# Two kinds of fp32 copies moved from ScalarE to VectorE in a stick-breaking attention layer

## The chip, the cores and the metric

One core of a Trainium2 chip runs the whole kernel in one launch. The metric is device time in microseconds, from single executions; a profile of one execution stands beside it. The profile calls TensorE PE (its weight loads PEld), VectorE DVE, ScalarE ACT, GpSimd POOL and SyncE SP.

## The reference

One pre-norm residual layer of depth 1 over x of 1 x 1024 x 1024 float32, with 16 heads of width 64. Only the first mixer is in use:

```python
h = rmsnorm(x, norm_g)
q, k, v, gate = split(h @ w_in, 4)            # w_in: 1024 x 4096
z = (q @ k.T) * 64 ** -0.5                    # per head
log_beta = log_sigmoid(z)
log_1m = where(key < query, log_beta - z, 0)
after = reverse_cumsum(log_1m) - log_1m
a = where(key < query, exp(log_beta + after), 0)
y = ((a @ v) * silu(gate)) @ w_out            # w_out: 1024 x 1024
out = rmsnorm(x + y, final_g)
```

## The kernel before, in words

**Precision.** Matrix products run on float32r operands. To keep fp32 accuracy, an operand is split in two: a high part, which is a copy into a float32r tile, and a low part, which is the original minus the high part. A product then has two or three matmuls. The low part of a tile can only be formed when its high part has been written.

**Pairs and slots.** The 16 heads are worked on in 8 pairs (p = 0 to 7), each in 16 slots (s = 0 to 15): slot s scores query block s % 8 of head s // 8 of the pair. `over_pairs` (L339) writes out the slots of the first and last pair and loops over the others. Every engine has its own function `slot(p, par, s)`, which fixes the order of its instructions by hand; semaphores join the engines. The width of a slot's block is 128 x (s % 8 + 1), so slots 7 and 15 are the widest, 1024.

A slot's attention work: TensorE computes scores z (L582). ScalarE takes two sigmoids of it: rest = sigmoid(-z) (L810) and beta = sigmoid(z) into a_group (L812). VectorE masks the diagonal of rest (L1018) and runs a multiplying scan over it (L1020). GpSimd masks the diagonal of beta (L1119) and multiplies beta by the scanned rest (L1122). TensorE transposes the result 128 x 128 at a time into t_ps (L645); at s = 4, 8, 12 and 0 of the next pair, the first such transpose waits for all blocks of a group of four or eight slots, so at 8 and 0 for the widest block. ScalarE copies t_ps to the high part aT (L795), VectorE forms the low part (L1001), and one slot later TensorE multiplies both with v into o_ps (L633).

**The projection beside it.** In the same slots TensorE projects k, v, q and gate of the next pair (L487), 12 matmuls of 512 columns a slot: k in slots 0 to 3, v in 4 to 7, q in 8 to 11, gate in 12 to 15, two halves of 512 tokens each. So in each even slot the bank proj_ps is full, and ScalarE copies it to `stage` (L720, in `to_stage`). Slots 2 and 4 take k, 6 and 8 take v, 10 and 12 take q, 14 and 0 the gate. For k and q, the rows of `stage` are then split into q_of or k_of in the tile `arena`, one head at a time (64 partitions each): the high parts by `heads_hi`, the low parts by `heads_lo` (L939). The low parts release the swaps of k on SP's queue (L370) and the scores of the next pair. v is transposed on TensorE (L496, in slots 6 and 8) and split by L713 and L946.

**Weights.** SP's queue loads w_raw for the unit after next in half units (L360), each when GpSimd has finished with the buffer (w_ready). The split into `w_split` stands at the end of slots 1, 2, 5, 6, 9, 10, 13 and 14 of pairs 0 to 6: high part by ScalarE (L747, `split_hi_w` of ScalarE), low part by GpSimd (`lo_w`, L1095), which waits for the high part and stands on GpSimd behind the product L1122 of the same slot. `w_split` is a ring of two units.

**Prologue.** Before the first slot, VectorE does the same two copies itself: `split_hi_w` of VectorE (L852) for the first four units of weights and `heads_hi` (L928) with `heads_lo` for the first pair. In the last pair the weights of w_out are split by ScalarE and VectorE, and in the tail by VectorE (high part, L970) and GpSimd (low part, L315).

**Order on each engine in a slot.** ScalarE: stage copy (L720), head copies (L740), gate (L777), o_ps (L787), high parts of t_ps (L795), o_split (L801), the two sigmoids, v's high part (L713), the weight copy (L747). VectorE: low parts of the heads (L939), gate (L983), o_ps (L991), low parts of t_ps (L1001), o_split (L1007), mask, scan, v's low part (L946). GpSimd: output gating (L1107, slots 1 and 5), mask, product, low part of the weights (L1095).

Of the kernel before, what the change touches and what calls it, by code (L numbers as in the profile page):

```python
# [17 lines left out]
ACT = mybir.ActivationFunctionType  # L18
# [43 lines left out]
def t_base(p):  # L62

    if isinstance(p, int) and p == PAIRS:
        return t_base(PAIRS - 1) + T_PER_PAIR - 2
    return T_PER_PAIR * p + (2 - FIRST_SKIPS)
# [6 lines left out]
def is_last(p):  # L73
    return isinstance(p, int) and p == PAIRS - 1
# [102 lines left out]
def stick_breaking_layer(nc, x, norm_g, w_in, w_out, final_g, out):  # L177
# [3 lines left out]
    with ExitStack() as ctx:  # L181
# [42 lines left out]
        def q_of(par, hh):  # L224
            return arena[:, par, 0, hh * S:(hh + 1) * S]

        def k_of(par, hh, swapped):
            return arena[:, par, 2 if swapped else 1, hh * S:(hh + 1) * S]
# [432 lines left out]
        def _(act):  # L661
# [69 lines left out]
                if h in (3, 5):  # L731
                    v_hi(0, h // 2 - 1, h // 2 - 1, h // 2 - 1)

            def heads_hi(kind, par, half):

                cols = slice(half * HALF, (half + 1) * HALF)
                for hh in range(2):
                    rows = slice(HD * hh, HD * hh + HD)
                    to = q_of(par, hh) if kind == "q" else k_of(par, hh, False)
                    last = nc.scalar.activation(to[rows, cols], stage[rows, half, :], ACT.Copy)  # L740
                last.then_inc(qk_hi, 1)

            def split_hi_w(ring, part, unit):

                act.wait_ge(proj_done, 2 * unit - 2)
                act.wait_ge(w_loaded[part], 16 * unit + 16)
                nc.scalar.activation(w_split[:, ring, 0, 4 * part:4 * part + 4, :],  # L747
                                     w_raw[:, part, :].rearrange("p (b n) -> p b n", b=4), ACT.Copy
                                     ).then_inc(w_hi, 1)

            act.wait_ge(w_hi, 2 * UNITS0 + 2)

            def slot(p, par, s):
                evac = evac_at(p, s)
                if evac:
                    kind, half, h = evac

                    if kind == "g" and (s == 0 or not is_last(p)):
                        act.wait_ge(qk_split, 4 * p + (4 if s == 0 else 7 + half))
                    elif kind == "v":  # L760
                        act.wait_ge(qk_split, 4 * p + 5 + half)
                    elif kind == "q":
                        act.wait_ge(t_done, t_base(p) + STEADY[8 if half else 6][0] + 1)
                    elif is_first(p):
                        act.wait_ge(qk_split, 3 + half)
                    else:
                        act.wait_ge(gate_ready, 2 * p - 1 + half)
                    to_stage(proj_ps, h, half)
                    if kind in "kq":
                        act.wait_ge(stage_ready, h + 1)  # L770
                        heads_hi(kind, 1 - par, half)
                if gate_at(p, s):
                    half, number = gate_at(p, s)

# [39 lines left out]
                if v_t_at(p, s) is not None:  # L814
                    t = v_t_at(p, s)
                    v_hi(1 - par, s // 8, t_base(p) + t, t % 2)
                if s % 4 in (1, 2) and not is_last(p):
                    split_hi_w((UNITS0 + 1 + s // 4) % 2, s % 4 - 1, UNITS0 + 4 * p + s // 4 + 1)
                if is_last(p):
                    for n in WO_BY_SLOT.get(s, ()):  # L820
                        wait_wo(act, n)
# [28 lines left out]
        def _(dve):  # L850
            def split_hi_w(ring, part):
                nc.vector.tensor_copy(w_split[:, ring, 0, 4 * part:4 * part + 4, :],  # L852
                                      w_raw[:, part, :].rearrange("p (b n) -> p b n", b=4)).then_inc(w_hi, 1)
# [64 lines left out]
                    rsqrt(slice(4, 8), 1)  # L918
            scale_x(X_DVE[3:])

            def heads_hi(kind, par, half, h, buf):

                dve.wait_ge(stage_ready, h + 1)
                cols = slice(half * HALF, (half + 1) * HALF)
                for hh in range(2):
                    rows = slice(HD * hh, HD * hh + HD)
                    to = q_of(par, hh) if kind == "q" else k_of(par, hh, False)
                    last = nc.vector.tensor_copy(to[rows, cols], stage[rows, buf, :])  # L928
                last.then_inc(qk_hi, 1)

            def heads_lo(kind, par, half, buf, count):

                dve.wait_ge(qk_hi, count)
                cols = slice(half * HALF, (half + 1) * HALF)
                for hh in range(2):
                    rows = slice(HD * hh, HD * hh + HD)
                    other = slice(HD - HD * hh, 2 * HD - HD * hh)
                    to = q_of(par, hh) if kind == "q" else k_of(par, hh, False)
                    last = nc.vector.tensor_tensor(to[other, cols], stage[rows, buf, :],  # L939
                                                   to[rows, cols].bitcast(F32), ALU.subtract)  # L940
                last.then_inc(qk_split, 1)

            def v_lo(par, half, t_index, t_bank):
                dve.wait_ge(t_hi, t_index + 1)
                blocks = slice(GQ * half, GQ * half + GQ)
                nc.vector.tensor_tensor(v_of(par)[:, blocks, 1:3, :],  # L946
                                        t_ps[t_bank][:, :].rearrange("p (b x d) -> p b x d", b=GQ, x=2),
                                        v_of(par)[:, blocks, 0:4:3, :].bitcast(F32), ALU.subtract
                                        ).then_inc(t_lo, 1)

            for n in range(KB, 2 * KB):
                lo_x(n)
                if n == KB + 2:
                    heads_hi("k", 0, 0, 0, 0)
                    heads_lo("k", 0, 0, 0, 1)
            for h, (kind, half) in enumerate(PROLOGUE):
                if h in (2, 4, 5):
                    heads_hi(kind, 0, half, h, h % 2)
                    heads_lo(kind, 0, half, h % 2, {2: 2, 4: 3, 5: 4}[h])
                if h in (3, 5):  # L960
                    v_lo(0, h // 2 - 1, h // 2 - 1, h // 2 - 1)
                if h in (2, 3):

                    dve.wait_ge(proj_done, h + 1)
                    next_w(2 * h)
                    next_w(2 * h + 1)
# [5 lines left out]
            def slot(p, par, s):  # L972
                evac = evac_at(p, s)
                if evac:
                    kind, half, h = evac
                    if kind in "kq":
                        heads_lo(kind, 1 - par, half, half, 4 * p + 5 + half + (2 if kind == "q" else 0))
                if gate_at(p, s):

                    half, number = gate_at(p, s)  # L980
# [41 lines left out]
                if v_t_at(p, s) is not None:  # L1022
                    t = v_t_at(p, s)
                    v_lo(1 - par, s // 8, t_base(p) + t, t % 2)
                if is_last(p):
                    for n in WO_BY_SLOT.get(s, ()):
                        dve.wait_ge(wo_hi, n + 1)
                        wo_lo_part(nc.vector, n)
# [129 lines left out]
```

## Time and profile before

| what | us |
|---|---|
| median of 3 runs | 736.91 |
| lowest and highest | 734.76, 739.67 |
| the profiled execution, its own time | 736.91 |
| its span | 735.1 |
| PE busy | 681.9 |
| DVE busy | 580.0 |
| ACT busy | 427.4 |
| POOL busy | 405.3 |

The span runs from the first to the last recorded instruction; the execution's own time has a little more around it. Busy time is the union of an engine's instructions, including the time in which an instruction that has started makes no progress. An idle time is put down to the event that ended it last.

### The profile page before, as it was taken

What the parts mean: (1) busy time and instruction counts of PE and PEld (TensorE: products, weight loads), DVE (VectorE), ACT (ScalarE), POOL (GpSimd) and SP (SyncE); (2) the same over time, 40 slices, a digit from 0 to 9 for tenths busy, and PEclk for the clock granted to TensorE, in tenths of its full rate; (3) what the DMA queues carried; (4) which work ended last, traced back from release to release, by engine and by line L of the source; (5) the groups of instructions that cost most, each with busy time, mean ns of one, the idle gap of its engine ahead of it and who ended that gap; (6) DMA issues with size and microseconds to landing.
All of it is one profiled execution on the core that took longest, in us unless ns stands there. A gap on an engine that the chain in (4) does not pass through costs nothing.

```text
span 735.1 us, 11133 instructions
## 1 busy us (share of the span) xinstructions
PE 681.9 (93%) x3426; PEld 568.2 (77%) x3426; DVE 580.0 (79%) x764; ACT 427.4 (58%) x795; POOL 405.3 (55%) x355
## 2 busy tenths in 40 slices
PE   5999999998999899989998999899989896999995
PEld 5787778787878787878787878787878675778884
DVE  5736969797889788988898789878987889844665
ACT  5616566575757575757575667575757474632432
POOL 2124747566666666666666666667575764544200
PEclk9999999999999999999999999999999898999999
DMA  7140300131014111411041013201410127722432
GB/s 285 31 115 19 97 30 30 57 101 32 27 58 115 29 30 43 129 29 28 15 137 49 15 30 114 64 22 29 115 57 29 58 88 233 281 86 67 132 131 101
DMA packets 28123, 57.65 MB, mean 78 GB/s; under 512 B 3376, under 2 KB 3376, under 8 KB 28080
## 3 DMA queue, kind: packets, MB, share of 16 engines
q1 hardware_dynamic: 25312, 51.13, 22.9%
q10 hardware_dynamic: 2736, 6.03, 2.2%
q8 instruction: 16, 0.26, 0.2%
q14 instruction: 27, 0.22, 0.1%
q0 software_dynamic: 32, 0.00, 0.0%
HBM read 37.23 MB, written 11.53 MB: 66 GB/s over the span
## 4 chain that ended last, share of the span: by engine, by line
PE 54%; DVE 19%; issue 15%; POOL 7%; ACT 3%; DMA 1%; DVEq 0%; ACTq 0%; POOLq 0%
PE proj_ps L487 23%; PE z_ps L562 7%; PE t_ps L645 7%; PE o_ps L633 7%; DVE rest L1020 6%; DVE rest L1018 4%; PE proj_ps L562 4%; PE z_ps L582 3%; POOL a_group L1122 3%; DVE aT L1001 3%; POOL a_group L1119 2%; PE o_ps L487 2%; POOL w_split L1095 2%; DVE arena L946 1%; DVE arena L939 1%
## 5 line engine op out<-in xcount | busy, mean ns | idle before, releaser
L487 PE MATMUL proj_ps<-hT,w_split 128*128 128x512 f32 x1464 | 362.7, 396 | 2.1 <-DVE hT L890 1.4
L487 PEld LDWEIGHTS proj_ps<-hT,w_split 128*128 128x128 f32 x1464 | 271.9, 189 | 58.0 <-DVE hT L890 2.3
L1122 POOL TENSOR_TENSOR a_group<-a_group,rest 128x128 f32<-128x128 f32 (+7 forms) x128 | 159.6, 1247 | 115.0 <-DVE rest L1020 111.1
L1020 DVE TENSOR_TENSOR_SCAN rest<-rest 128x128 f32<-128x128 f32 (+7 forms) x128 | 215.6, 1684 | 4.4
L1119 POOL TENSOR_TENSOR a_group<-a_group,before 128x128 f32<-128x128 f32 x128 | 127.0, 992 | 102.2 <-ACT a_group L812 101.9
L795 ACT ACTIVATE aT<-t_ps 128x512 fp32r<-128x512 f32 (+2 forms) x160 | 81.1, 532 | 88.2 <-PE t_ps L645 86.3
L1001 DVE TENSOR_TENSOR aT<-t_ps,aT 128x512 fp32r<-128x512 f32 (+2 forms) x160 | 93.3, 604 | 26.5 <-ACT aT L795 24.4
L1095 POOL TENSOR_TENSOR w_split<-w_raw,w_split 128x512 fp32r<-128x512 f32 x64 | 90.2, 1410 | 37.4 <-DVE w_split L852 37.4
L645 PE MATMUL t_ps<-ident,a_group 128*128 128x128 f32 x576 | 87.4, 278 | 23.0 <-POOL a_group L1122 22.0
L645 PEld LDWEIGHTS t_ps<-ident,a_group 128*128 128x128 f32 x576 | 70.1, 143 | 35.6 <-issue 25.2
L582 PE MATMUL z_ps<-arena 128*128 128x512 f32 (+2 forms) x384 | 96.3, 366 | 0.3 <-DVE arena L939 0.3
L1018 DVE TENSOR_TENSOR rest<-rest,not_before 128x128 f32<-128x128 f32 x128 | 87.9, 687 | 5.4 <-ACT rest L810 5.3
L810 ACT ACTIVATE rest<-z_ps 128x128 f32<-128x128 f32 (+7 forms) x128 | 83.8, 654 | 9.9 <-PE z_ps L582 9.2
L939 DVE TENSOR_TENSOR arena<-stage,arena 64x512 fp32r<-64x512 f32 x64 | 46.0, 718 | 54.6 <-ACT arena L740 54.1
L633 PE MATMUL o_ps<-aT,arena 128*128 128x512 f32 (+2 forms) x320 | 83.3, 366 | 3.1 <-DVE aT L1001 3.1
L812 ACT ACTIVATE a_group<-z_ps 128x128 f32<-128x128 f32 (+7 forms) x128 | 84.3, 658 | 0.0
L633 PEld LDWEIGHTS o_ps<-aT,arena 128*128 128x128 f32 x320 | 60.6, 190 | 17.9 <-DVE aT L1001 4.9
L720 ACT ACTIVATE stage<-proj_ps 128x512 f32<-128x512 f32 x61 | 36.4, 597 | 64.9 <-PE proj_ps L487 64.9
L582 PEld LDWEIGHTS z_ps<-arena 128*128 128x128 f32 x384 | 59.6, 190 | 5.1 <-DVE arena L939 0.8
L787 ACT ACTIVATE oT<-o_ps 64x512 f32<-64x512 f32 x32 | 18.9, 592 | 68.4 <-PE o_ps L633 68.4
L562 PE MATMUL z_ps<-arena,hT 128*128 128x512 f32 x246 | 57.7, 391 | 0.0
L562 PEld LDWEIGHTS z_ps<-arena,hT 128*128 128x128 f32 x246 | 45.8, 188 | 9.4
(90 smaller groups left out, 522.2 us busy)
## 6 DMA issues: line engine op xcount, KB each, us to landing
w_raw<-w_in SPq DMA_DIRECT2D x64, 256.0 KB, 2.6
arena<-arena SPq DMA_DIRECT2D x32, 256.0 KB, 4.1
wo_raw<-w_out SPq DMA_DIRECT2D x16, 256.0 KB, 3.8
o_hi_scratch<-o_split SPq DMA_DIRECT2D x14, 256.0 KB, 2.1
o_lo_scratch<-o_split SPq DMA_DIRECT2D x14, 256.0 KB, 2.4
hT<-o_hi_scratch SPq DMA_DIRECT2D x14, 256.0 KB, 5.4
hT<-o_lo_scratch SPq DMA_DIRECT2D x14, 256.0 KB, 6.2
a_group<-x SPq DMA_DIRECT2D x14, 256.0 KB, 3.6
```

What stands on the lines that cost most here:

```text
L487: mm = nc.tensor.matmul(bank[:, :], w_split[:, ring, wl, b, :], hT[:, hl, b, half * HALF:(half + 1) * HALF], start=(b == 0 and n == 0), st ...
L562: mm = nc.tensor.matmul(bank[:, :], hT[:, ol, b, tokens], w_out_of(nh, wl)[:, b, :], start=(b == first and m == 0), stop=(b == last and m ...
L582: mm = nc.tensor.matmul(z[:, c0:c1], q, k_of(par, hh, swapped)[:, c0 - first:c1 - first], start=not swapped, stop=swapped)
L633: mm = nc.tensor.matmul(o_ps[:, c:HALF], v_of(apar)[:, j, 2 * ahh:2 * ahh + 2, :] .rearrange("p x d -> p (x d)"), moving, start=(j == 0 an ...
L645: last = nc.tensor.transpose(t_ps[t % 2][:, i2 * P:(i2 + 1) * P], a_g[grp][:, i2, j * P:(j + 1) * P], ident[:, :])
L812: nc.scalar.activation(a_g[grp][:, i % GQ, 0:width], z_ps[s % 2][:, first:first + width], ACT.Sigmoid, scale=SCALE).then_inc(beta_ready, 1)
L1001: nc.vector.tensor_tensor(lo, t_ps[t % 2][:, rel * P:HALF], hi.bitcast(F32), ALU.subtract).then_inc(t_lo, 1)
L1018: nc.vector.tensor_tensor(diagonal, diagonal, not_before[:, :], ALU.max).then_inc(rest_masked, 1)
L1020: nc.vector.tensor_tensor_scan(span, span, span, 1.0, ALU.mult, ALU.bypass).then_inc(scan_done, 1)
L1095: nc.gpsimd.tensor_tensor(to[:, 1], w_raw[:, part, :].rearrange("p (b n) -> p b n", b=4), to[:, 0].bitcast(F32), ALU.subtract).then_inc(w_ ...
L1119: nc.gpsimd.tensor_tensor(diagonal, diagonal, before[:, :], ALU.mult).then_inc(beta_masked, 1)
L1122: nc.gpsimd.tensor_tensor(a, a, rest[:, s % 2, S + 1 - width:S + 1], ALU.mult).then_inc(a_ready, 1)
```

## The change

In the slots (not in the prologue), the two kinds of high-part copies are done by VectorE, not ScalarE. The head copies come right ahead of their low parts, in one helper `split_heads`, for the evacuations of slots 2, 4, 10 and 12. The weight copies stand at the end of VectorE's slot, with the two waits that ScalarE had. ScalarE's copies and its wait for the prologue's weight copies go. The prologue's work is the same. Nothing changes on TensorE, GpSimd or SP.

```diff
@@ ScalarE
-            def heads_hi(kind, par, half):
-                cols = slice(half * HALF, (half + 1) * HALF)
-                for hh in range(2):
-                    rows = slice(HD * hh, HD * hh + HD)
-                    to = q_of(par, hh) if kind == "q" else k_of(par, hh, False)
-                    last = nc.scalar.activation(to[rows, cols], stage[rows, half, :], ACT.Copy)
-                last.then_inc(qk_hi, 1)
-
-            def split_hi_w(ring, part, unit):
-                act.wait_ge(proj_done, 2 * unit - 2)
-                act.wait_ge(w_loaded[part], 16 * unit + 16)
-                nc.scalar.activation(w_split[:, ring, 0, 4 * part:4 * part + 4, :],
-                                     w_raw[:, part, :].rearrange("p (b n) -> p b n", b=4), ACT.Copy
-                                     ).then_inc(w_hi, 1)
-
-            act.wait_ge(w_hi, 2 * UNITS0 + 2)
...
                     to_stage(proj_ps, h, half)
-                    if kind in "kq":
-                        act.wait_ge(stage_ready, h + 1)
-                        heads_hi(kind, 1 - par, half)
...
-                if s % 4 in (1, 2) and not is_last(p):
-                    split_hi_w((UNITS0 + 1 + s // 4) % 2, s % 4 - 1, UNITS0 + 4 * p + s // 4 + 1)
@@ VectorE
-            def heads_hi(kind, par, half, h, buf):
+            def split_heads(kind, par, half, h, buf, count):
                 dve.wait_ge(stage_ready, h + 1)
...
                     last = nc.vector.tensor_copy(to[rows, cols], stage[rows, buf, :])
                 last.then_inc(qk_hi, 1)
-
-            def heads_lo(kind, par, half, buf, count):
-
                 dve.wait_ge(qk_hi, count)
-                cols = slice(half * HALF, (half + 1) * HALF)
...
                     if kind in "kq":
-                        heads_lo(kind, 1 - par, half, half, 4 * p + 5 + half + (2 if kind == "q" else 0))
+                        split_heads(kind, 1 - par, half, h, half,
+                                    4 * p + 5 + half + (2 if kind == "q" else 0))
...
+                if s % 4 in (1, 2) and not is_last(p):
+                    part = s % 4 - 1
+                    unit = UNITS0 + 4 * p + s // 4 + 1
+                    dve.wait_ge(proj_done, 2 * unit - 2)
+                    dve.wait_ge(w_loaded[part], 16 * unit + 16)
+                    split_hi_w((UNITS0 + 1 + s // 4) % 2, part)
```

## Rows read from the trace of the kernel before

**Rows 1.** The page, part 1: busy time, share, instructions.
```profile
PE 681.9 (93%) x3426; PEld 568.2 (77%) x3426; DVE 580.0 (79%) x764; ACT 427.4 (58%) x795; POOL 405.3 (55%) x355
```

**Rows 2.** Windows, one steady stretch: us, busy us of each engine, clock, DMA.
```profile
288.00:364.00 76.00, 72.37 (x374) 60.61 (x373) 64.81 (x76) 49.43 (x93) 48.65 (x43) 1.00 0.19 55
```

**Rows 3.** Waits of PE in 288 to 364: total us, times, longest.
```profile
PE t_ps L645 <- POOL a_group L1122: 3.0, 2, 1.7
PE o_ps L633 <- DVE aT_pad L1001: 0.5, 1, 0.5
```

**Rows 4.** Groups of instructions over the span: busy, mean ns, idle before, releaser.
```profile
L939 DVE TENSOR_TENSOR arena<-stage,arena 64x512 fp32r<-64x512 f32 x64 | 46.0, 718 | 54.6 <-ACT arena L740 54.1
...
L747 ACT ACTIVATE w_split<-w_raw 128x512 fp32r<-128x512 f32 x56 | 35.8, 639 | 0.5
L740 ACT ACTIVATE arena<-stage 64x512 fp32r<-64x512 f32 x56 | 35.3, 630 | 1.2
...
L928 DVE CAST arena<-stage 64x512 fp32r<-64x512 f32 x8 | 3.4, 420 | 9.7 <-ACT stage L720 9.7
```

**Rows 5.** Line L852 alone: shortest, median and longest duration in ns.
```profile
L852 DVE CAST w_split<-w_raw x8: 419/424/914, 13.2 to 49.6; 128x512 fp32r<-128x512 f32 x8
```

**Rows 6.** Timeline of the tail: start us, us, engine, line, operation.
```profile
677.41 1.29 POOL L315 TENSOR_TENSOR arena<-wo_raw,arena 128x512 fp32r<-128x512 f32 x1 [0.36 <-DVE arena L970]
677.86 1.13 DVE L970 CAST arena<-wo_raw 128x512 fp32r<-128x512 f32 x1
```

**Rows 7.** Timeline, slots 6 to 8.
```profile
312.07 0.66 DVE L946 TENSOR_TENSOR arena<-t_ps,arena 128x512 fp32r<-128x512 f32 x1
312.30 1.77 POOL L1122 TENSOR_TENSOR a_group<-a_group,rest 128x896 f32<-128x896 f32 x1 [2.02 <-DVE rest L1020]
312.66 0.41 DVE L1001 TENSOR_TENSOR aT<-t_ps,aT 128x256 fp32r<-128x256 f32 x1
312.99 1.24 DVE L1018 TENSOR_TENSOR rest<-rest,not_before 128x128 f32<-128x128 f32 x1
...
313.66 0.40 PE L633 MATMUL o_ps<-aT,arena 128*128 128x256 f32 x2
...
314.03 1.34 POOL L1095 TENSOR_TENSOR w_split<-w_raw,w_split 128x512 fp32r<-128x512 f32 x1
314.26 3.25 DVE L1020 TENSOR_TENSOR_SCAN rest<-rest 128x1024 f32<-128x1024 f32 x1
...
315.32 2.45 POOL L1119 TENSOR_TENSOR a_group<-a_group,before 128x128 f32<-128x128 f32 x1
...
317.62 0.30 DVE L1018 TENSOR_TENSOR rest<-rest,not_before 128x128 f32<-128x128 f32 x1
...
317.85 2.00 POOL L1122 TENSOR_TENSOR a_group<-a_group,rest 128x1024 f32<-128x1024 f32 x1
...
319.99 1.43 PE L645 MATMUL t_ps<-ident,a_group 128*128 128x128 f32 x8 [1.73 <-POOL a_group L1122]
```

**Rows 8.** Timeline, slot 14 to 0, and the next pair's slot 0.
```profile
349.38 1.77 POOL L1122 TENSOR_TENSOR a_group<-a_group,rest 128x896 f32<-128x896 f32 x1 [2.02 <-DVE rest L1020]
...
357.40 1.07 PE L645 MATMUL t_ps<-ident,a_group 128*128 128x128 f32 x8 [1.25 <-POOL a_group L1122]
...
432.54 1.07 PE L645 MATMUL t_ps<-ident,a_group 128*128 128x128 f32 x8 [1.25 <-POOL a_group L1122]
```

**Rows 9.** Timeline, slot 4.
```profile
295.93 0.60 ACT L720 ACTIVATE stage<-proj_ps 128x512 f32<-128x512 f32 x1 [1.50 <-PE proj_ps L487]
...
296.79 1.09 POOL L1122 TENSOR_TENSOR a_group<-a_group,rest 128x512 f32<-128x512 f32 x1 [1.23 <-DVE rest L1020]
...
297.86 1.39 DVE L939 TENSOR_TENSOR arena<-stage,arena 64x512 fp32r<-64x512 f32 x2 [1.21 <-ACT arena L740]
...
299.28 0.42 DVE L1001 TENSOR_TENSOR aT<-t_ps,aT 128x256 fp32r<-128x256 f32 x1
...
300.23 0.40 PE L633 MATMUL o_ps<-aT,arena 128*128 128x256 f32 x2
```

More of the change, by code:

```diff
@@ L953, in _ @@
                 if n == KB + 2:
-                    heads_hi("k", 0, 0, 0, 0)
-                    heads_lo("k", 0, 0, 0, 1)
+                    split_heads("k", 0, 0, 0, 0, 1)
             for h, (kind, half) in enumerate(PROLOGUE):
                 if h in (2, 4, 5):
-                    heads_hi(kind, 0, half, h, h % 2)
-                    heads_lo(kind, 0, half, h % 2, {2: 2, 4: 3, 5: 4}[h])
+                    split_heads(kind, 0, half, h, h % 2, {2: 2, 4: 3, 5: 4}[h])
                 if h in (3, 5):
```

## The prediction

> **What bounds the kernel now.** I read the page's busy line first [rows 1]: TensorE is busy 681.9 of 735.1 us (93%), VectorE 580.0 (79%), ScalarE 427.4 (58%), GpSimd 405.3 (55%). So TensorE sets the pace, VectorE is the nearest to it, and ScalarE, from which the change takes work, has the most room of the three that touch PSUM. Then a steady stretch of 76 us by windows [rows 2]: TensorE 72.37, VectorE 64.81, ScalarE 49.43, GpSimd 48.65, clock 1.00. One pair of heads lasts 75.14 us: the product that starts slot 0 releases TensorE at 357.40 and, one pair later, at 432.54 [rows 8]. In the stretch the chain of waits for TensorE holds two kinds only [rows 3]: 3.0 us for GpSimd's product (L1122) in two waits, and 0.5 us for VectorE's low part (L1001). Nothing there waits for ScalarE. The two big waits are at slots 8 and 0, where the transposes need the widest block.
>
> How that wait is made is seen in the timeline of slots 6 to 8 [rows 7]. The scan of 1024 starts at 314.26 and ends at 317.51, then the product runs 317.85 to 319.85, then TensorE goes on at 319.99. VectorE and GpSimd do not run freely beside each other there. The mask L1018 (0.30 us at 317.62) takes 1.24 us from 312.99, ending 0.16 us after GpSimd's product of 312.30 ends at 314.07. The scan waits in the same way for GpSimd's weight subtraction (314.03 to 315.37), and GpSimd's mask L1119 (315.32) lasts 2.45 us, ending 0.26 us behind the scan. VectorE's operations with a PSUM input (L946 at 312.07, L1001 at 312.66) keep 0.66 and 0.41 us right beside GpSimd's product. So the operations of both engines on SBUF alone take turns, and one that waits gets its turn before the other engine's next. This line of turns, not ScalarE, ends the wait of TensorE.
>
> **What the change moves.** ScalarE loses 56 weight copies of 639 ns and 56 head copies of 630 ns [rows 4]: 35.8 + 35.3 = 71.1 us. No wait of TensorE in the stretch ends on ScalarE, so I price this at 0; its ends are a loss of nothing and, from the other side, all of TensorE's waits, 3.5 us a pair. VectorE gains 56 casts of w_split (in the prologue 419 to 914 ns, median 424) and 56 casts of half height (420 ns) [rows 4, 5]. In the seven pairs that have them that is 16 x 0.42 = 6.7 us a pair, against 76 - 64.81 = 11.2 us of idle time [rows 2]. The Trainium skill, "VectorE: DVE Perf Modes", section on the TRN2 errata, has a formula of 58 cycles plus half the elements at 0.96 GHz for an fp32 copy, which is an estimate of 0.33 us each and 5.2 us a pair; the rows show 0.42, and the measurement decides.
>
> These casts take turns with GpSimd too: in the tail a cast started at 677.86, 0.45 us after a GpSimd subtraction (677.41, 1.29 us), lasted 1.13 us and ended 0.29 us behind it [rows 6]. A cast is therefore 0.42 us when free, up to 1.1 or more when it meets GpSimd, and it delays GpSimd by about 0.3 to 0.4 when it comes first.
>
> Some of it is covered. The low part L939 today waits 54.1 us in all for the copies on ScalarE [rows 4], 1.9 us at each of 28 evacuations. With both on one engine, two ScalarE copies (2 x 0.63 us) become two casts (0.84), all of it in that idle time. The semaphore between cast and L939 stays. What is queued behind the casts in VectorE's order: in the even slots the low parts L1001, which TensorE needs in the next slot, then the mask and the scan; for the weight casts, which stand at the end of slots 1, 2, 5, 6, 9, 10, 13, 14, the L1001 of the next slot, its mask and scan. GpSimd's weight subtraction L1095 waits for the cast, and GpSimd's next mask and product stand behind it. The weight load on SP's queue waits for L1095; its data are used two or more slots on, so I give it nothing. The swaps of k on SP's queue wait for L939, and are needed in the next pair: nothing.
>
> **Slots 6 to 8 (first term).** The cast of slot 6 comes behind L946, about 312.7, while GpSimd's product holds until 314.07 [rows 7]. It ends 0.29 later, 314.36. L1001 then ends at 314.8 where it ended at 313.07, and TensorE's L633, which started at 313.66, starts about 1.1 us late; that is inside TensorE's wait of 1.73 us at 319.99, so by itself it is free. L1095, released by the cast, runs from about 314.5 to 315.8; the mask L1018 gets its turn then and ends at 316.0; the scan (2.14 us after its turn came, from 315.37 to 317.51) ends at 318.1 instead of 317.51: 0.6 us. GpSimd's mask L1119, which used to fall behind the scan, now waits in time to come before it, 0.26 more. The cast of slot 5 adds its 0.29 in the same line of turns. Together 1.15 us. Low end 0.6 (only the first), high end 1.9 (slot 8's mask, which came at 317.6 just before the product, now comes after it and waits another 0.75).
>
> **Slots 12 to 0 (second term).** GpSimd's product of slot 14 starts at 349.38 as the scan releases it [rows 8]. The cast is next on VectorE and needs no signal, so it goes first: 0.42. Everything from there to the transposes at 357.40 is a line of turns or a dependence. The cast of slot 13 adds 0.29, the later low parts of slot 12 about 0.2. Together 0.9; low end 0.42, high end 1.5.
>
> **Slots 2, 4, 10, 12 (third term).** In slot 4 [rows 9] the stage copy ends at 296.53. With no GpSimd the casts and L939 (1.39) would end near 298.9, 0.35 earlier than now (299.25). But the product of slot 3 (296.79, 1.09 us) comes between the two casts: 300.0, 0.75 later than now. Then L1001 ends at 300.45 where it ended at 299.70, and TensorE's L633 started at 300.23: 0.2 us of stall, 0.5 if GpSimd's mask comes between as well. I take 0.4 for slot 4, 0.25 each for 2 and 10, 0.05 for 12: 0.95 us; low end 0.1, high end 1.7.
>
> **The sum.** 1.15 + 0.9 + 0.95 = 3.0 us a pair, times 7 pairs = 21 us. The profiled execution took 736.91 us, which is also the median shown: 757.9, so 758. By the ends, 1.1 and 5.1 us a pair: 744.6 and 772.6. By the page's 0.33 us the sum would be lower by 16 x 0.09 = 1.4 us a pair at most, 10 us in all.
>
> **Rivals.** (A) Hidden. VectorE has 11.2 us of idle per 76 and gets 6.7; the casts of the heads stand where it waited. If the weight casts too find gaps, and only that of slot 14, which stands right in the line, costs its 0.42, the time is 736.9 + 7 x 0.42 = 740. For it: 28 waits of 1.9 us. Against it: from 312.3 to 319.9 [rows 7] one of the two engines holds the turn without a gap.
> (B) Faster. ScalarE's parts (sigmoids, high parts) come up to 1.3 us earlier in the even slots and so release GpSimd's mask and TensorE's next work earlier. If that closed half of TensorE's 3.5 us of waits a pair, 1.75 x 7 = 12 us, the time is 725. It decides from where the product at 317.85 starts earlier than today; its whole price if all waits go is 24.5 us (712). Against it: the product waits for the scan, and there is no ScalarE operation between. The Trainium skill, "Perfetto Trace Analysis", section "Optimizing Scalar/DVE Operations", says that where VectorE has a fast mode it will be the faster place for an operation, though less so when it is saturated; the rows have 424 ns against 639, which would favour this rival, but VectorE at 85% of the stretch speaks against it.
> (C) VectorE becomes the bound. If every cast costs its whole time on the path, 6.7 x 7 = 47 us, 784. For it: the gapless stretch before slot 8. Against it: VectorE's idle time above.
>
> **Chances.** Forecast 0.70, A 0.14, B 0.06, C 0.10. Within 1% (7.4 us, about what a measurement of this kernel can tell) is A: 0.14. Faster is B: 0.06. Slower is the forecast, whose low end lies just outside 1%, and C: 0.80. The range runs from 739, to hold A, to 773, the forecast's high end; it leaves out B and C, 0.16.
>
> **What would show it.** ScalarE near 356 us busy. VectorE near 630 to 650, its casts with a mean well over 0.42 (I expect 0.6 to 0.7), and GpSimd's product with waits inside it. TensorE's busy time as before, its wait at slots 8 and 0 longer by about 1 us each, and new or longer waits for L1001 in the odd slots. A pair of 78 us. Wrong if the pair stays at 75.1 (A), if the two waits shrink (B), or if VectorE has hardly any idle time left and TensorE waits in nearly all slots (C).

## The result and the profile after

The changed kernel takes 747.10 us (median of 4) against 736.89 us of the kernel before (median of 4), 10.2 us more. The ratio over all executions, three more of the changed kernel among them, is 1.0153 (95% interval 1.0117 to 1.019), which would be 11.3 us: slower, and by less than 2%. The forecast was 758. Its span is 744.3 us in the profiled execution.

Part 1 of the page after, which answers to [rows 1], and the windows answering to [rows 2], a stretch at full clock:

```profile
PE 684.9 (92%) x3426; PEld 564.8 (76%) x3426; DVE 644.8 (87%) x876; ACT 362.1 (49%) x683; POOL 393.9 (53%) x355
```
```profile
136.00:212.00 76.00, 71.13 (x365) 58.63 (x364) 72.75 (x89) 39.13 (x74) 46.57 (x42) 1.00 0.20 56
```

ScalarE has lost 65 us of busy time and VectorE has gained 65, so that VectorE is busy 72.75 us in 76 and TensorE 1.24 us less than before. GpSimd's busy time, which counts waits inside its instructions, fell by 11 us. The waits of TensorE in the same stretch, answering to [rows 3]:

```profile
PE t_ps L645 <- POOL a_group L1099: 2.7, 2, 1.4
PE o_ps L633 <- DVE aT L972: 1.4, 2, 1.2
PE o_ps L633 <- DVE aT_pad L972: 0.7, 1, 0.7
```

The two waits at slots 8 and 0 have not grown (3.0 before). What is new is 1.4 us for a low part on VectorE. The groups of the casts (L828 weights, L904 heads) and of the low parts of the heads (L911), answering to [rows 4]:

```profile
L904 DVE CAST arena<-stage 64x512 fp32r<-64x512 f32 x64 | 48.7, 761 | 24.6 <-ACT stage L720 24.1
L911 DVE TENSOR_TENSOR arena<-stage,arena 64x512 fp32r<-64x512 f32 x64 | 45.2, 706 | 1.5
...
L828 DVE CAST w_split<-w_raw 128x512 fp32r<-128x512 f32 x64 | 38.1, 598 | 2.5 <-DMA w_raw<-w_in 2.5
```

The pace of a pair is read most closely from the starts of L645 at slots 0 and 8, the two waits. **First half** is from slot 0 to 8, **second half** from 8 to 0. In pairs at full clock the kernel before has 37.72 and 37.41 us. After, one start at slot 0, then the next at slot 8 and at slot 0 (timeline of TensorE):

```profile
209.04 0.63 PE L645 MATMUL t_ps<-ident,a_group 128*128 128x128 f32 x4 [1.25 <-POOL a_group L1099]
```
```profile
248.32 0.30 PE L645 MATMUL t_ps<-ident,a_group 128*128 128x128 f32 x1 [1.43 <-POOL a_group L1099]
286.07 0.30 PE L645 MATMUL t_ps<-ident,a_group 128*128 128x128 f32 x1 [1.25 <-POOL a_group L1099]
```

The halves are 39.28 and 37.75 to 37.76: 1.56 us more in the first, 0.35 in the second, 1.91 a pair. This is the measure of the experiments, since whole times are also moved by the clock, as the last section shows.

Where the largest part of the first half's loss arises, in the timeline of slots 6 to 8 after, answering to [rows 7]:

```profile
317.56 0.66 DVE L918 TENSOR_TENSOR arena<-t_ps,arena 128x512 fp32r<-128x512 f32 x1
...
317.78 1.77 POOL L1099 TENSOR_TENSOR a_group<-a_group,rest 128x896 f32<-128x896 f32 x1 [2.03 <-DVE rest L991]
318.14 1.70 DVE L828 CAST w_split<-w_raw 128x512 fp32r<-128x512 f32 x1
...
319.75 0.41 DVE L972 TENSOR_TENSOR aT<-t_ps,aT 128x256 fp32r<-128x256 f32 x1
319.91 1.28 POOL L1072 TENSOR_TENSOR w_split<-w_raw,w_split 128x512 fp32r<-128x512 f32 x1 [0.36 <-DVE w_split L828]
320.09 1.25 DVE L989 TENSOR_TENSOR rest<-rest,not_before 128x128 f32<-128x128 f32 x1
320.22 0.51 PE L633 MATMUL o_ps<-aT,arena 128*128 128x256 f32 x2 [1.02 <-DVE aT L972]
...
321.15 0.51 POOL L1096 TENSOR_TENSOR a_group<-a_group,before 128x128 f32<-128x128 f32 x1
...
321.38 2.43 DVE L991 TENSOR_TENSOR_SCAN rest<-rest 128x1024 f32<-128x1024 f32 x1
...
323.95 2.09 POOL L1099 TENSOR_TENSOR a_group<-a_group,rest 128x1024 f32<-128x1024 f32 x1 [2.29 <-DVE rest L991]
```

The cast is asked for 0.36 us after the product has begun and lasts 1.70 us, 0.29 past the product's end. L1001 (here L972) and TensorE's L633 wait for it, and the weight subtraction, released by the cast, takes the turn ahead of the mask (L989), which ends 0.15 behind it. GpSimd's own mask (L1096) comes before the scan, where it came behind it before. All of this is as predicted, down to the 0.29.

The cast of slot 14 is another matter (timeline, the end of slot 14):

```profile
353.58 2.16 DVE L991 TENSOR_TENSOR_SCAN rest<-rest 128x896 f32<-128x896 f32 x1
...
355.67 0.40 DVE L828 CAST w_split<-w_raw 128x512 fp32r<-128x512 f32 x1
355.89 1.81 POOL L1099 TENSOR_TENSOR a_group<-a_group,rest 128x896 f32<-128x896 f32 x1 [2.02 <-DVE rest L991]
```

It comes first, as predicted, but the product starts 0.15 us behind the scan as ever, beside the cast, and lasts 1.81 us instead of 1.77. The cast costs it 0.04 us, not 0.42. When the product starts, 0.22 us behind the cast, only 0.18 us of the cast are left; 0.04 of them show.

The cast of slot 5 is the other small one (timeline, end of slot 5, and in the kernel before the product of the same slot):

```profile
232.13 1.91 POOL L1096 TENSOR_TENSOR a_group<-a_group,before 128x128 f32<-128x128 f32 x1
233.71 0.61 DVE L828 CAST w_split<-w_raw 128x512 fp32r<-128x512 f32 x1
234.12 1.61 POOL L1099 TENSOR_TENSOR a_group<-a_group,rest 128x768 f32<-128x768 f32 x1
```
```profile
231.43 1.55 POOL L1122 TENSOR_TENSOR a_group<-a_group,rest 128x768 f32<-128x768 f32 x1
```

It is asked for behind GpSimd's mask and ends 0.28 us past it, as a cast that comes second does. But the product starts 0.08 us behind the mask all the same and lasts 1.61 us instead of 1.55. So 0.06 of the 0.28 is passed on. The same is seen in slot 13.

How late GpSimd's products start against the kernel before agrees with both. Counted from the wait at slot 0 it is 0.80 us at slot 4, 0.79 at 5, 0.84 at 6 and 1.45 at 7; counted from the wait at slot 8 it is 0.26 at slots 12 and 13, 0.32 at 14 and 0.35 at 15.

### The profile page after: what moved, and what is told of

Read it like the earlier page. It is cut to its first block, busy times and chain, and to the rows that moved or that the text cites. A ratio compares the mean times of both kernels' runs of the same rounds, so it can differ in the third digit from the quotient of the medians.

```text
span 744.3 us, 11168 instructions
## 1 busy us (share of the span) xinstructions
PE 684.9 (92%) x3426; PEld 564.8 (76%) x3426; DVE 644.8 (87%) x876; ACT 362.1 (49%) x683; POOL 393.9 (53%) x355
## 4 chain that ended last, share of the span: by engine, by line
PE 46%; DVE 27%; issue 15%; POOL 7%; ACT 3%; DMA 1%; DVEq 0%; POOLq 0%; ACTq 0%
PE proj_ps L487 20%; PE z_ps L562 7%; DVE rest L991 6%; PE t_ps L645 5%; DVE rest L989 5%; PE o_ps L633 5%; DVE aT L972 4%; PE proj_ps L562 4%; POOL a_group L1099 3%; PE z_ps L582 3%; DVE arena L904 2%; POOL a_group L1096 2%; DVE w_split L828 2%; PE o_ps L487 2%; DVE o_split L978 2%
## 5 line engine op out<-in xcount | busy, mean ns | idle before, releaser
L1099 POOL TENSOR_TENSOR a_group<-a_group,rest 128x128 f32<-128x128 f32 (+7 forms) x128 | 162.1, 1267 | 157.1 <-DVE rest L991 154.3
L991 DVE TENSOR_TENSOR_SCAN rest<-rest 128x128 f32<-128x128 f32 (+7 forms) x128 | 210.2, 1642 | 4.4
L1096 POOL TENSOR_TENSOR a_group<-a_group,before 128x128 f32<-128x128 f32 x128 | 113.8, 889 | 78.6 <-ACT a_group L790 78.4
L972 DVE TENSOR_TENSOR aT<-t_ps,aT 128x512 fp32r<-128x512 f32 (+2 forms) x160 | 93.4, 605 | 18.0 <-ACT aT L773 16.0
L645 PE MATMUL t_ps<-ident,a_group 128*128 128x128 f32 x576 | 86.7, 276 | 21.1 <-POOL a_group L1099 20.1
L633 PE MATMUL o_ps<-aT,arena 128*128 128x512 f32 (+2 forms) x320 | 85.8, 373 | 12.0 <-DVE aT L972 12.0
L645 PEld LDWEIGHTS t_ps<-ident,a_group 128*128 128x128 f32 x576 | 69.3, 142 | 33.2 <-issue 22.7
L989 DVE TENSOR_TENSOR rest<-rest,not_before 128x128 f32<-128x128 f32 x128 | 87.5, 684 | 2.1 <-ACT rest L788 2.0
L633 PEld LDWEIGHTS o_ps<-aT,arena 128*128 128x128 f32 x320 | 57.0, 188 | 34.6 <-DVE aT L972 24.6
L904 DVE CAST arena<-stage 64x512 fp32r<-64x512 f32 x64 | 48.7, 761 | 24.6 <-ACT stage L720 24.1
```

The costliest lines, as they stand in the source:

```text
L633: mm = nc.tensor.matmul(o_ps[:, c:HALF], v_of(apar)[:, j, 2 * ahh:2 * ahh + 2, :] .rearrange("p x d -> p (x d)"), moving, start=(j == 0 an ...
L645: last = nc.tensor.transpose(t_ps[t % 2][:, i2 * P:(i2 + 1) * P], a_g[grp][:, i2, j * P:(j + 1) * P], ident[:, :])
L972: nc.vector.tensor_tensor(lo, t_ps[t % 2][:, rel * P:HALF], hi.bitcast(F32), ALU.subtract).then_inc(t_lo, 1)
L989: nc.vector.tensor_tensor(diagonal, diagonal, not_before[:, :], ALU.max).then_inc(rest_masked, 1)
L991: nc.vector.tensor_tensor_scan(span, span, span, 1.0, ALU.mult, ALU.bypass).then_inc(scan_done, 1)
L1096: nc.gpsimd.tensor_tensor(diagonal, diagonal, before[:, :], ALU.mult).then_inc(beta_masked, 1)
```

## The experiments

**1 and 2. One kind of copy at a time.** Heads only: the weight copies stay on ScalarE. Weights only: the head copies stay there.

Heads only, in VectorE's slot (ScalarE has its `split_hi_w` again, with a semaphore w_hi_act):

```diff
-                if s % 4 in (1, 2) and not is_last(p):
...
-                    split_hi_w((UNITS0 + 1 + s // 4) % 2, part)
```

Weights only, where `hi` is False the copies are left to ScalarE's `heads_hi`:

```diff
                         split_heads(kind, 1 - par, half, h, half,
-                                    4 * p + 5 + half + (2 if kind == "q" else 0))
+                                    4 * p + 5 + half + (2 if kind == "q" else 0), False)
```

> Only the head copies are on VectorE, the weight copies stay on ScalarE. Measure of place: the time from TensorE's wait at slot 0 to that at slot 8 (first half: 37.72 us before, 39.28 changed) and from 8 to 0 (second half: 37.41 before, 37.76 changed), in pairs at full clock. Theory (what a cast costs hangs on what it meets): the head casts make the delays of 0.19 us at slot 2, 0.4 at slot 4 and 0.18 at slots 10 to 12, so first half 38.3, second half 37.6, 7 x 0.8 = 5.5 us over the kernel before, 742.4. Rival (VectorE's load: each cast costs the same share): half of 1.91 us a pair, the same in both halves, 38.2 and 37.9, 743.6. The first half does not tell them apart, the second does.

> Only the weight copies are on VectorE, the head copies stay on ScalarE. Theory: the cast of slot 6 costs 0.95 us and the other seven together 0.17, so first half 38.7, second half 37.5 to 37.6, 7 x 1.1 = 7.9 us over the kernel before, 744.8. Rival (load): 38.2 and 37.9, 743.6.

Heads only: 743.27 us, ratio 1.0115 (1.0083 to 1.0147), halves 38.20 to 38.22 and 37.59. Weights only: 744.01 us, ratio 1.0112 (1.0082 to 1.0143), halves 38.47 to 38.54 and 37.51.

The waits at slot 0 and then at slot 8 in the timeline of heads only:

```profile
361.24 0.41 PE L649 MATMUL t_ps<-ident,a_group 128*128 128x128 f32 x2 [1.25 <-POOL a_group L1113]
```
```profile
399.46 0.30 PE L649 MATMUL t_ps<-ident,a_group 128*128 128x128 f32 x1 [1.74 <-POOL a_group L1113]
```

They lie 38.22 us apart. So the head casts cost 0.48 + 0.18 = 0.66 us a pair, and the weight casts 0.75 + 0.10 = 0.85. A like share for each cast would have put the same into both halves; it isn't so. The second halves bear the theory out; the weights' first half is 0.2 smaller than it said. Together the two kinds make 1.51 us and not 1.91; where 0.3 of the missing 0.4 lies is seen under 11 and 12.

**3 and 4. The cast of slot 6.** In one kernel it alone stays on ScalarE (with a semaphore of its own); in the other it stays on VectorE, but right behind the scan, ahead of v's low part.

The edit of the second in VectorE's slot, where `cast_w(p, s)` is the weight cast with its two waits:

```diff
+                if s in (6,) and not is_last(p):
+                    cast_w(p, s)
                 if v_t_at(p, s) is not None:
                     t = v_t_at(p, s)
                     v_lo(1 - par, s // 8, t_base(p) + t, t % 2)
-                if s % 4 in (1, 2) and not is_last(p):
...
+                if s in (1, 2, 5, 9, 10, 13, 14) and not is_last(p):
+                    cast_w(p, s)
```

> As changed, but the weight copy of slot 6 alone stays on ScalarE. Theory: this one of 16 casts of a pair costs half of the loss, because it is asked for while GpSimd's product of 896 columns is running and L1001's successor in the queue and GpSimd's weight subtraction both wait for it; first half 38.3, second half 37.76, 7 x 0.95 = 6.7 us less than the changed kernel, 740.4. Rival (load): a sixteenth of 13.4 us, 746.3.

> As changed, with all 16 casts on VectorE, but in slot 6 the weight cast stands right behind the scan and ahead of v's low part, so that it is asked for before GpSimd's product can start. Theory: it then costs what the cast of slot 14 costs, about 0.05 us, and the first half is 38.3 to 38.4, second half 37.76, time 740.4 to 741. Rival (load): same number of casts, same 747.1 and 39.28. Second rival (the cast costs GpSimd its 0.42 in that place, as predicted for slot 14): first half 38.8, 743.7.

By the halves both did what the theory said of the place. With the copy on ScalarE the first half is 38.30 in three pairs, as expected, and 38.60 in the three others (on which more below); with the cast asked for first it is 38.65 in all; the second halves are 37.76. Compared at 38.60, one of 16 casts makes 0.68 of the 1.91 us, and the same cast one operation earlier is nearly free, 0.05. Its rows in 4 (timeline, end of slot 6):

```profile
316.74 0.40 DVE L831 CAST w_split<-w_raw 128x512 fp32r<-128x512 f32 x1
316.96 1.80 POOL L1111 TENSOR_TENSOR a_group<-a_group,rest 128x896 f32<-128x896 f32 x1 [2.02 <-DVE rest L1001]
317.06 0.68 DVE L921 TENSOR_TENSOR arena<-t_ps,arena 128x512 fp32r<-128x512 f32 x1
```

By the whole time both missed: 747.75 us (ratio 1.0175, 1.0136 to 1.0214) and 747.37 us (1.0158, 1.0098 to 1.0217), no less than the changed kernel. Their single executions run from 742.45 us at a mean granted clock of 0.986 to 750.90 at 0.968. I had not allowed for the clock, which the last section takes up.

**5. ScalarE kept loaded.** Three small ACTIVATEs into a spare tile stand where each copy stood.

```diff
+                    for n in range(3):
+                        last = nc.scalar.activation(spare[:, 4 * n:4 * n + 4], g_col[:, 0:4], ACT.Copy)
+                    last.then_inc(spare_done, 1)
```

> As changed, and ScalarE keeps a load in place of the copies that it lost: for each removed copy three ACTIVATEs of 4 columns into a spare tile, in the places of the old copies (336 in all; by the small ACTIVATEs of the tail about 0.2 to 0.3 us each, so 0.6 to 0.9 us for a copy of 0.63). Theory: ScalarE's relief is worth nothing, so the halves stay at 39.28 and 37.76 and the time within 2 us of 747.1. Rival (the relief masked a part of the loss, which is why the loss was 1.9 and not 3.0 us a pair): the halves grow by 0.3 to 0.5 each, 5 to 7 us more, 752 to 754.

They were shorter than expected, 215 and 193 ns: 41 us in all for the 71 removed. The halves are 39.08 to 39.11 and 37.77, the time 746.69 us. Nothing grew: the rival's 0.3 to 0.5 a half is not there, and relief of ScalarE did not mask a part of the loss. Nor is it exactly nothing. The first half is 0.18 shorter, and this arises at slot 4: up to slot 3 VectorE's scans are 0.05 us later than in the changed kernel, from slot 4 on 0.2 earlier, for the reason given under 11 and 12.

**6. The cast of slot 14 asked for late**, in slot 15 behind the low parts.

```diff
+                if s - 1 in (14,) and not is_last(p) and not is_tail(p):
+                    cast_w(p, s - 1)
...
+                if s in (1, 2, 5, 6, 9, 10, 13) and not is_last(p):
+                    cast_w(p, s)
```

> As changed, but the weight cast of slot 14 stands in slot 15 behind the low parts, so that it is asked for while GpSimd's product of 896 columns runs. Theory (order of asking decides): the cast waits the product out, the mask of slot 15 and the scan of 1024 fall later as in slots 6 and 7, and the second half grows from 37.76 to 38.2 to 38.7, 3 to 6.5 us more. Rival (the cast is cheap in slot 14 because of its place before the gate's slot or of the missing operation on v, not because it is asked for first): second half stays within 0.1 of 37.76.

Timeline of slots 14 and 15 in it:

```profile
279.68 1.77 POOL L1111 TENSOR_TENSOR a_group<-a_group,rest 128x896 f32<-128x896 f32 x1 [2.02 <-DVE rest L1003]
279.77 1.96 DVE L831 CAST w_split<-w_raw 128x512 fp32r<-128x512 f32 x1
```

Asked for 0.09 us behind the product, the cast lasts 1.96 us. The second half grows from 37.76 to 38.08, 0.32 us, in the direction of the theory and short of the size it gave. Here the cast stands behind the low parts, so it can't hold them up as that of slot 6 does. The time is 752.94 us, ratio 1.0229 (1.0167 to 1.029); seven times 0.32 us are 2.2 of the 5.8 us over the changed kernel, and between 90 and 580 us its profile has five spells at a lower clock, that of the changed kernel two.

**7 and 8. GpSimd's weight subtraction out of the line.** In the kernel before and in the changed one, the subtraction of slots 6 and 14 stands behind the product of the next slot.

In GpSimd's slot, behind the product, `lo_w_of(p, s)` being the subtraction of slot s:

```diff
-                if s % 4 in (1, 2) and not is_last(p):
-                    n = 2 * (UNITS0 + 4 * p + s // 4 + 1) + s % 4 - 1
-                    lo_w(n, (UNITS0 + 1 + s // 4) % 2, s % 4 - 1)
+                if s in (1, 2, 5, 9, 10, 13) and not is_last(p):
+                    lo_w_of(p, s)
+                if s - 1 in (6, 14) and not is_last(p):
+                    lo_w_of(p, s - 1)
```

> The kernel before (all copies on ScalarE), but GpSimd's weight subtraction of slots 6 and 14 stands behind the product of slots 7 and 15. Theory (the line of turns between VectorE and GpSimd ends TensorE's wait): the scan of 1024 no longer waits 1.1 us for the subtraction, so each half loses 0.8 to 1.1 us: 36.7 and 36.5, TensorE's waits shrink from 1.7 and 1.25 to below 0.9, and the time falls by 11 to 15 us, 722 to 726. Rival (the two engines' work in turns is the bound as a sum, whatever its order): the subtraction comes back at slots 8 and 0, halves unchanged, 736 to 737.

> The changed kernel with the same move of GpSimd's weight subtraction. Theory: the same 0.8 to 1.1 us a half, 38.2 to 38.5 and 36.7 to 36.9, 11 to 15 us less than the changed kernel, 732 to 736. But L1001's wait behind the cast of slot 6 stays, so at least 0.6 us a half stays over the kernel before with the same move. Rival (sum bound): unchanged, 747.

The kernel before with this move takes 722.78 us, ratio 0.9812 (0.9755 to 0.987): faster than both kernels of this study, by 14 us and 24 us. The halves are 37.19 and 36.49: the second fell by 0.92 as expected, the first by 0.53 only. Seven pairs of 1.45 us make 10 of the 14 us. The rest isn't in the pairs at full clock; the mean granted clock is 0.990 to 0.994 here and 0.979 to 0.990 in the kernel before. TensorE's waits fell to 0.9 to 1.0 us and not below 0.9. Slots 6 to 8 in its timeline:

```profile
306.47 1.78 POOL L1126 TENSOR_TENSOR a_group<-a_group,rest 128x896 f32<-128x896 f32 x1 [2.03 <-DVE rest L1020]
...
307.17 1.23 DVE L1018 TENSOR_TENSOR rest<-rest,not_before 128x128 f32<-128x128 f32 x1
...
308.20 0.51 POOL L1123 TENSOR_TENSOR a_group<-a_group,before 128x128 f32<-128x128 f32 x1
308.43 2.43 DVE L1020 TENSOR_TENSOR_SCAN rest<-rest 128x1024 f32<-128x1024 f32 x1
...
311.01 2.10 POOL L1126 TENSOR_TENSOR a_group<-a_group,rest 128x1024 f32<-128x1024 f32 x1 [2.29 <-DVE rest L1020]
...
313.06 1.39 POOL L1095 TENSOR_TENSOR w_split<-w_raw,w_split 128x512 fp32r<-128x512 f32 x1
313.25 0.63 PE L649 MATMUL t_ps<-ident,a_group 128*128 128x128 f32 x4 [1.03 <-POOL a_group L1126]
```

Where [rows 7] have 3.25 us for the scan of 1024, here it takes 2.43: it waits for the short mask, not for the subtraction. An edit of the order on GpSimd alone, with all copies on ScalarE as before, shortens both halves. This shows that the line of turns of the two engines ends a part of TensorE's waits: the wait at slot 8 fell from 1.73 to 1.03 us.

The changed kernel with the move takes 737.26 us, over the expected 732 to 736, ratio to before 1.0007 (0.9978 to 1.0036), halves 39.00 and 36.72. The second half fell by 1.04 as expected; the first by 0.28 only. At slot 8 TensorE now waits 0.35 us, and the time is lost in slot 7 instead (timeline, slots 6 to 8):

```profile
238.05 1.69 DVE L831 CAST w_split<-w_raw 128x512 fp32r<-128x512 f32 x1
...
240.13 0.51 PE L636 MATMUL o_ps<-aT,arena 128*128 128x256 f32 x2 [1.19 <-DVE aT L982]
...
244.99 1.21 PE L648 MATMUL t_ps<-ident,a_group 128*128 128x128 f32 x6 [0.35 <-POOL a_group L1109]
```

TensorE's wait for L1001 behind the cast of slot 6, which I had called free because the wait at slot 8 would take it up, costs as soon as that wait is gone: without that cast, in 9, the first half is 0.5 to 0.8 us shorter.

**9 and 10. The same move, with the cast of slot 6 back on ScalarE, and with it asked for first.** The edits are those of 3 and 4 with that of 8.

> The changed kernel with GpSimd's weight subtraction of slots 6 and 14 behind the next product, and the weight copy of slot 6 alone back on ScalarE. With the subtraction moved, the first half stayed at 39.0 us with a wait of only 0.35 at slot 8; theory: there TensorE was held in slot 7 by L1001 behind the cast of slot 6. Without that cast the first half is 37.6 to 37.9, the second stays at 36.7, and the time is 7 x 1.2 = 8.5 us less, 729. Rival (the other 15 casts fill the first half): first half 38.7 or more, 735 or more.

> The same, but the cast of slot 6 is on VectorE right behind the scan, ahead of v's low part. Theory (a cast that is asked for ahead of GpSimd's product costs 0.05 us): within 0.1 us a half of the run with that copy on ScalarE, 37.7 to 38.0 and 36.7, time 729 to 730. Rival (the turn is lost in any place): first half 38.2 or more.

The times are 733.83 us (ratio 0.9972, 0.995 to 0.9994) and 733.45 us (0.9976, 0.9951 to 1.0001); the halves 38.20 to 38.52 and 36.72, and 38.50 to 38.57 and 36.72. The cast in its early place is again worth as much as no cast. But only 3.4 to 3.8 us of the expected 8.5 came back, and the first halves lie between what the theory and the rival said: the other casts still cost over 1 us in the first half against the kernel of experiment 7. No run takes them away one by one, but the timelines say where the loss arises. Counted from slot 0, VectorE's scans in 9 are later than in 7 by 0.68 us at slot 2, 0.72 at slot 3, 1.27 at slot 4 (0.96 in pairs with a half of 38.20) and 1.31 at slot 6 (1.00). So nearly all of it arises in slots 1 to 4, where the casts of the heads stand, with two of the weights beside them. VectorE, waits inside its operations counted, is busy 37.90 of 38.52 us in this half, and 33.72 of 37.20 in 7: in this half rival C, VectorE as the bound, is near.

**11 and 12. What joins heads and weights in slots 2 to 5.** One execution each: the weight copies of slots 5 and 6, or of 1, 2 and 6, on ScalarE.

> The changed kernel with the weight copies of slots 5 and 6 on ScalarE. With only slot 6 back, the first half is 38.60 us in pairs at full clock, 0.88 over before, while the head casts alone make 0.48 and all weight casts but that of slot 6 hardly 0.1; so 0.3 to 0.4 us come from head and weight casts together. Theory (slot 5's cast stands in the line of turns up to slot 8, 0.29 us as predicted): the first half falls to 38.2 to 38.35. Rival (it is the casts of slots 1 and 2, close to the head casts of slots 2 and 4): 38.5 to 38.6.

> The changed kernel with the weight copies of slots 1, 2 and 6 on ScalarE. Theory (slot 5): first half 38.5 to 38.6. Rival (slots 1 and 2): 38.2 to 38.35.

747.71 and 745.87 us, beside 741.68 for the kernel before. Neither theory holds: both kernels have first halves of 38.51 to 38.57 in some pairs and 38.24 to 38.29 in others, nearly the two values of 3. The timeline of slot 4 says what they are. Heads only first, then the last kernel:

```profile
377.50 1.39 DVE L927 TENSOR_TENSOR arena<-stage,arena 64x512 fp32r<-64x512 f32 x2
378.23 0.99 POOL L1110 TENSOR_TENSOR a_group<-a_group,before 128x128 f32<-128x128 f32 x1 [1.04 <-ACT a_group L804]
```
```profile
379.74 1.69 DVE L927 TENSOR_TENSOR arena<-stage,arena 64x512 fp32r<-64x512 f32 x2
380.42 0.46 POOL L1119 TENSOR_TENSOR a_group<-a_group,before 128x128 f32<-128x128 f32 x1 [1.00 <-ACT a_group L804]
...
381.94 0.50 PE L637 MATMUL o_ps<-aT,arena 128*128 128x256 f32 x2 [0.17 <-DVE aT L995]
```

In the first, GpSimd's mask comes 0.73 us after the start of the pair of subtractions, finds the second one begun and waits. In the second it comes at 0.68 us, gets its turn between them, and VectorE ends 0.30 us later. TensorE follows with 0.3 us. A shift of 0.05 us in arrival is worth 0.3 us a pair. This is the "0.5 if GpSimd's mask comes between as well" of the prediction. In the changed kernel every pair at full clock is of the second kind, as here:

```profile
225.35 1.65 DVE L911 TENSOR_TENSOR arena<-stage,arena 64x512 fp32r<-64x512 f32 x2
226.00 0.46 POOL L1096 TENSOR_TENSOR a_group<-a_group,before 128x128 f32<-128x128 f32 x1 [0.97 <-ACT a_group L790]
```

Heads only has the first kind in all its pairs at full clock, at 0.72 to 0.74 us. This is 0.3 of the 0.4 us that the two kinds of copies cost together beyond their sum. Experiment 5 has the first kind too, at 0.73 to 0.75: with more to do, ScalarE is later with the sigmoid that the mask waits for (the mask starts 17.10 us behind slot 0 for 16.96 in the changed kernel), and the mask then waits its turn. Arrivals of 0.69 us are found on both sides, so which kind a pair takes is a matter of hundredths of a microsecond, in other words of luck.

## Why the prediction came out as it did

The direction held, and so did the mechanism in slots 2, 4, 6 and 10; the size was twice too large, 21 us for 10.2. Term by term, in us a pair:

| term | predicted | measured | from |
|---|---|---|---|
| slots 6 to 8, cast of slot 6 | 0.86 | 0.68 | 39.28 - 38.60 (changed, 3) |
| slots 6 to 8, cast of slot 5 | 0.29 | about 0.05 | 38.60 - 38.56 (3, 11) |
| slots 12 to 0 | 0.9 | 0.17 | 0.35 - 0.18 (changed, 1) |
| slots 2, 4, 10, 12 | 0.95 | 0.66 to 1.0 | 1; with the mask in between |
| sum | 3.0 | 1.91 | |

The first row has the mask of GpSimd ahead of the scan, as predicted. The measured column reaches 1.91 with 1.0 in its last row, the 0.3 of slot 4 in it.

By its time the result lies nearer to rival A (740) than to the forecast (758), and of the weight casts A was right for all but one: the other seven together cost 0.85 - 0.68 = 0.17 us a pair. It was wrong in which one costs, slot 6 and not slot 14, and in the heads, which it had as free.

**The steps that failed** are two prices. The first is that of a cast that comes first: "the cast is next on VectorE and needs no signal, so it goes first: 0.42". The order was right, the price was not. I took the cast to keep GpSimd out for as long as it lasts, and the runs show 0.04 us (slot 14 after, slot 6 in experiment 4): the product comes 0.22 us later than the cast anyway, and goes on nearly untouched beside what is left. The second is the 0.29 "in the same line of turns" for the casts of slots 5 and 13. They do end 0.28 us past GpSimd's mask, but GpSimd's next product does not wait for that, and 0.05 to 0.06 us are passed on. In slot 6 the 0.29 is passed on, because the weight subtraction waits for the cast itself, and L1001 stands behind it. A cast that comes second was priced rightly in its own length, 1.70 us with 0.29 past the product. [rows 6] has this second case only; I had no row for the first, and even the low end of that term took the full 0.42.

The Trainium skill, "SBUF — State Buffer", section "Summary: rules for kernel authors", has it that of a VectorE operation in a 2-port mode and a GpSimd operation beside it the second one to issue fully blocks until the first finishes. The trace agrees for the cast behind the product. For the product behind the cast it shows a loss of 0.04 us where 0.18 us of the cast were left, and the measurement decides.

**The cast's own length** was right, 0.40 to 0.42 us. The estimate of 0.33 us was low. The same section of the Trainium skill's "VectorE: DVE Perf Modes", on the TRN2 errata, also gives a measured fixed part of about 150 cycles; with 256 cycles more that is an estimate of 0.42 us, and the trace agrees with it.

**The price of ScalarE's relief**, 0, held to within 0.2 us a pair (experiment 5), and what there is of it is a loss, not a gain: the relieved ScalarE lets GpSimd's mask come just early enough to get between in slot 4.

**The wait in slot 7**, called free, was free here and is not when the wait at slot 8 is cut (experiment 8).

**What was said of the profile.** ScalarE 362 us for "near 356", VectorE 645 within 630 to 650, casts 598 and 761 ns for "0.6 to 0.7", all near. A pair of 77.04 us for 78. TensorE's busy time, which was to stay, rose from 681.9 to 684.9. "GpSimd's product with waits inside it" is hardly seen: with 896 columns its mean is 1,806 ns for 1,793 before. Wrong was "its wait at slots 8 and 0 longer by about 1 us each": they are 1.43 and 1.25 us for 1.73 and 1.25. TensorE and the line of turns come late together, so the loss shows as later arrival and as the new waits for L1001, and only the time between two waits shows it in full.

1.91 us a pair makes 13.4 us, and the medians 10.2; the interval of the ratio, 8.6 to 14.0 us, holds both. In the two profiles the last wait at slot 0 ends at 582.80 and 595.90 us, and what follows, which the change leaves alone, is 152.3 us long before and 148.4 after. So 3.9 us of the loss do not show in these two executions. The granted clock can be a part of it: in this stretch, up to its last 10 us, it is low in two spells of 6.8 us before and in two of 3.4 after, which the change gives no reason for.

## What to carry to other kernels

When two engines take turns, ask in which order two operations are asked for, and not only how long they are: the same 0.4 us cast cost 0.05 us a pair ahead of the other engine's long operation and 0.68 us behind it. Before work is moved between engines, ask which operation ends the wait of the bounding engine, and what stands in its line of turns; here that was a subtraction on a third engine, and moving it later gave 10 us by the halves and 14 in the whole time, while taking 71 us of work from an engine outside the line gave nothing. Compare the time between two fixed points of a steady loop as well as the total, since the total also holds the clock.

## What the runs showed of the hardware

The granted clock falls to its lower level, 1.2 of 2.4 GHz, for a few microseconds now and then, and in some kernels more often. Windows of 5 us in the changed kernel's profile, the second of them right after the wait at slot 0 that ends at 286.07 us (the third figure from the right is the granted clock):

```profile
280.00:285.00 5.00, 4.14 (x21) 3.02 (x19) 4.99 (x4) 1.83 (x6) 4.92 (x3) 1.00 0.22 57
285.00:290.00 5.00, 3.93 (x16) 3.29 (x17) 4.85 (x8) 2.09 (x5) 3.56 (x5) 0.69 0.00 0
290.00:295.00 5.00, 5.00 (x27) 4.28 (x26) 2.95 (x6) 2.63 (x6) 1.92 (x2) 0.97 0.01 3
```

That half took 40.11 instead of 39.28 us, 0.83 more; such a spell in a second half cost 1.2 (38.97 for 37.76, experiment 3). Single executions of one kernel differ by it: the kernel before took 732.9 us at a mean clock of 0.990, 736.6 at 0.986 and 742.0 at 0.979; the changed one 746.6 at 0.989 and 751.7 at 0.975. Between 90 and 580 us, the profile of experiment 3 has four such spells, that of 4 five, that of the changed kernel two, that of the kernel before one, those of 7, 8, 9 and 10 none.

It is why experiments 3 and 4 gained in the halves and not in the median. At like clocks they are faster than the changed kernel: at 0.975 the changed one took 751.7 us, experiment 3 took 749.3 and 749.8 and experiment 4 took 747.9; at 0.982 it is 749.4 and, in experiment 3, 745.9 and 746.2.

What makes the spells more frequent is open, and no run was made for it. The length of TensorE's waits alone does not say it: at slots 8 and 0 they are 1.73 and 1.25 us in the kernel before, with one spell, and 1.45 and 1.25 in experiment 6, with five. In 7, 9 and 10, with none, they are 0.9 to 1.3.
